# Expert biases as three bfloat16 parts, picked in one TensorE pass over 96 rows

### What is the reference?

```python
h = h + moe(rms_norm(h, ffn_norm[i]), w_router[i], b_router[i], w_gate[i], b_gate[i],
            w_up[i], b_up[i], w_down[i], b_down[i])
```

### Which lines change?

GpSimd loads the gate and up biases three times (rows 0 to 95), rounds them to bfloat16, subtracts, and rounds the remainder twice more, so that the three parts of a value stand in rows e, 32+e and 64+e; rows 96 to 127 are zero. One bfloat16 matmul pass over all 128 rows then sums the three parts. The bias of the extra rows becomes two steps, each of which starts its accumulation. The loads start once the query and key columns of `Z` and the pooling matrix are no longer read.

```diff
-        bias_gu = Z[:, 0, 0:512]
+        bias_gu = Z[:, 0, 0:1024].bitcast(BF16)
+        bias_rest = Z[:, 0, 2048:4096]
...
-        pick_bias = moe[:, 3432:3432 + CAP]
+        pick_bias = moe[:, 3432:3432 + CAP // 2].bitcast(BF16)
...
+            pool.wait_ge(sem("qk_turned"), 4)
+            pool.wait_ge(sem("pooled"), 1)
+            for part in range(3):
+                for i, name in enumerate(("b_gate", "b_up")):
+                    pool.dma_start(bias_rest[E * part:E * (part + 1), D * i:D * (i + 1)], w[name][0]).then_inc(sem("router_loaded"), 16)
+            pool.memset(bias_gu[3 * E:4 * E, :], 0.0)
+            pool.wait_ge(sem("router_loaded"), 16 * 6)
+            for part in range(3):
+                rows96 = slice(0, E * (3 - part))
+                last = pool.tensor_copy(bias_gu[rows96, :], bias_rest[rows96, :])
+                if part < 2:
+                    step(last)
+                    rows96 = slice(0, E * (2 - part))
+                    step(pool.tensor_tensor(bias_rest[rows96, :], bias_rest[rows96, :], bias_gu[rows96, :], ALU.subtract))
+            last.then_inc(sem("consts"), 1)
+            pool.wait_ge(sem("consts"), 2)
+
             pool.wait_ge(sem("mix_ready"), 4)
-            for dst, src in ((wrt, w["w_router"][0].rearrange("(c p) e -> p c e", p=P)),
-                             (bias_gu[0:E, :], w["b_gate"][0][:, 0:512]),
-                             (bias_gu[E:2 * E, :], w["b_gate"][0][:, 512:1024]),
-                             (bias_gu[2 * E:3 * E, :], w["b_up"][0][:, 0:512]),
-                             (bias_gu[3 * E:4 * E, :], w["b_up"][0][:, 512:1024]),
-                             (bias_dn, w["b_down"][0])):
+            for dst, src in ((wrt, w["w_router"][0].rearrange("(c p) e -> p c e", p=P)), (bias_dn, w["b_down"][0])):
                 pool.dma_start(dst, src).then_inc(sem("router_loaded"), 16)
...
                 def gate_up_bias(q, p):
                     after(pe, k, q, "dve", "picked", p)
                     after(pe, k, q, "dve", "bias", p)
-                    for r in range(4):
-                        rows32 = slice(E * r, E * (r + 1))
-                        pe.matmul(bank(4 + r // 2)[CAP * (r % 2):CAP * (r % 2 + 1)], pick_bias[rows32, :], bias_gu[rows32, :],
-                                  start=True, stop=True, skip_group_check=True)
+                    for i in range(2):
+                        halves(bank(4 + i), pick_bias[:, :], lambda j: bias_gu[:, D * i + 512 * j:D * i + 512 * (j + 1)], True)
...
-                    def x_bias(r):
-
-                        if r:
-                            pe.wait_ge(sem("x_pe"), X_PE[f"bias{r - 1}"])
-                        rows32 = slice(E * r, E * (r + 1))
+                    def x_bias(i):
+
                         for t in range(4):
-                            last = pe.matmul(bank(6)[32 * t:32 * (t + 1), P * r:P * (r + 1)], pick_bias[rows32, 0:32],
-                                             bias_gu[rows32, t:512:4], start=False, stop=True, skip_group_check=True)
-                        if r < 3:
-                            last.then_inc(sem("x_pe"), 1)
+                            pe.matmul(bank(6)[32 * t:32 * (t + 1), 256 * i:256 * (i + 1)], pick_bias[:, 0:32],
+                                      bias_gu[:, D * i + t:D * (i + 1):4], start=True, stop=True, skip_group_check=True)
...
                         pe.wait_ge(sem("x_dve"), X_DVE["picked"])
+                        x_bias(0)
                         x_gate_up(0).then_inc(freed(0), 1)
-                        x_bias(0)
-                        x_gate_up(1, range(2))
-                        x_bias(1)
-                        x_gate_up(1, range(2, 4)).then_inc(freed(1), 1)
+                        x_gate_up(1).then_inc(freed(1), 1)
                         gate_up_slot(2, 0, filled)
+                        x_bias(1)
                         x_gate_up(2).then_inc(freed(2), 1)
-                        x_bias(2)
                         gate_up_slot(3, 0, filled).then_inc(sem("x_pe"), 1)
-                        x_gate_up(3, range(2))
-                        x_bias(3)
-                        x_gate_up(3, range(2, 4)).then_inc(freed(3), 1)
+                        x_gate_up(3).then_inc(freed(3), 1)
```

More of the change, by code:

```diff
@@ L164, in two_blocks @@
         ORDER, RANK_OF_EXTRA, NO_RANK = 34, 68, ROUNDS[0] * E
-        X_PE = {name: n + 1 for n, name in enumerate(("gathered", "turned", "gate", "bias0", "bias1", "bias2", "up", "hid", "down", "back"))}
+        X_PE = {name: n + 1 for n, name in enumerate(("gathered", "turned", "gate", "up", "hid", "down", "back"))}
         X_DVE = {name: n + 1 for n, name in enumerate(("one_hot", "picked", "min", "clip", "prod", "hidden", "gated"))}
@@ L933, in experts @@
                 dve.wait_ge(sem("logits"), k + 1)
-                dve.wait_ge(sem("router_loaded"), 16 * (6, 8)[k])
+                dve.wait_ge(sem("router_loaded"), 16 * (8, 10)[k])
                 for a in range(TT):
@@ L1363, in _ @@
                 tt(v, v, hnorm[:, None, :].broadcast_to([P, 4, P]), ALU.mult).then_inc(sem("g_silu"), 1)
-            dve.wait_ge(sem("consts"), 2)
+            dve.wait_ge(sem("consts"), 3)
             dve.wait_ge(sem("chosen_A"), 2)
@@ L1560, in experts @@
                 turn_h(k, 3)
-                pe.wait_ge(sem("router_loaded"), 16 * (6, 8)[k])
+                pe.wait_ge(sem("router_loaded"), 16 * (8, 10)[k])
                 wr, width = (wrt, wrt2)[k], P // STRIPS[k]
@@ L1622, in halves @@
                     return last
+                if k == 0:
+                    pe.wait_ge(sem("consts"), 2)
                 def gate_up_bias(q, p):
@@ L1757, in chained, with x_gate_up @@
                         down(q, p, *main(p, 0))
-                    def x_gate_up(s, chunks=range(4)):
+                    def x_gate_up(s):
                         v, out = slot(s, 4, 1024), 256 * (s // 2)
-                        for c in chunks:
+                        for c in range(4):
                             cc = 4 * (s % 2) + c
@@ L1766, in x_gate_up @@
                                 last = pe.matmul(bank(6)[32 * t:32 * (t + 1), out:out + 256], x_picked[:, 32 * chunk:32 * (chunk + 1)],
-                                                 v[:, c, t:1024:4], start=cc == 0, stop=True, skip_group_check=True)
+                                                 v[:, c, t:1024:4], start=False, stop=True, skip_group_check=True)
                         return last
-                    def x_bias(r):
-                        if r:
-                            pe.wait_ge(sem("x_pe"), X_PE[f"bias{r - 1}"])
-                        rows32 = slice(E * r, E * (r + 1))
+                    def x_bias(i):
                         for t in range(4):
-                            last = pe.matmul(bank(6)[32 * t:32 * (t + 1), P * r:P * (r + 1)], pick_bias[rows32, 0:32],
-                                             bias_gu[rows32, t:512:4], start=False, stop=True, skip_group_check=True)
-                        if r < 3:
-                            last.then_inc(sem("x_pe"), 1)
+                            pe.matmul(bank(6)[32 * t:32 * (t + 1), 256 * i:256 * (i + 1)], pick_bias[:, 0:32],
+                                      bias_gu[:, D * i + t:D * (i + 1):4], start=True, stop=True, skip_group_check=True)
                     def chained_with_extra(p):
@@ L1797, in chained_with_extra @@
                         pe.wait_ge(sem("x_dve"), X_DVE["picked"])
+                        x_bias(0)
                         x_gate_up(0).then_inc(freed(0), 1)
-                        x_bias(0)
-                        x_gate_up(1, range(2))
+                        x_gate_up(1).then_inc(freed(1), 1)
+                        gate_up_slot(2, 0, filled)
                         x_bias(1)
-                        x_gate_up(1, range(2, 4)).then_inc(freed(1), 1)
-                        gate_up_slot(2, 0, filled)
                         x_gate_up(2).then_inc(freed(2), 1)
-                        x_bias(2)
                         gate_up_slot(3, 0, filled).then_inc(sem("x_pe"), 1)
-                        x_gate_up(3, range(2))
-                        x_bias(3)
-                        x_gate_up(3, range(2, 4)).then_inc(freed(3), 1)
+                        x_gate_up(3).then_inc(freed(3), 1)
                         scatter(q, p - 1)
```

### What did one profiled run look like?

How to read it: one execution, slowest core, us unless ns; L and a number is a source line. 1 busy time by engine, 2 the same in 40 slices (tenths; PEclk the granted TensorE clock), 3 DMA queues, 4 the chain that set the end, 5 groups by cost and what they waited for, 6 DMA issues and landing times.

```text
span 1812.1 us, 28778 instructions
## 1 busy us (share of the span) xinstructions
PE 1701.0 (94%) x12185; PEld 772.9 (43%) x12185; DVE 394.8 (22%) x946; ACT 248.5 (14%) x528; POOL 28.0 (2%) x107
## 2 busy tenths in 40 slices
PE   8999999999999999999999999999999888888887
PEld 4543333333333323333333336656456555555554
DVE  3542112121212111112111122432331111111111
ACT  2311111110211101000000012031011111111111
POOL 3020000000000000000000000000000000000000
PEclk9999999999999999999999999999999999999999
DMA  9549999999999997999999995321278999999997
GB/s 315 206 169 430 428 428 428 428 428 428 427 428 428 428 420 321 429 428 429 429 429 428 428 381 186 139 93 47 96 279 373 429 428 428 428 428 428 428 429 300
DMA packets 72727, 655.25 MB, mean 362 GB/s; under 512 B 13184, under 2 KB 14992, under 8 KB 35440
## 3 DMA queue, kind: packets, MB, share of 16 engines
q1 hardware_dynamic: 69936, 651.91, 86.6%
q0 software_dynamic: 528, 1.98, 0.4%
q10 hardware_dynamic: 2224, 0.79, 0.2%
HBM read 653.62 MB, written 1.05 MB: 361 GB/s over the span
## 4 chain that ended last, share of the span: by engine, by line
PE 63%; DMA 34%; DVE 2%; SPq 1%; issue 1%; ACT 0%; DVEq 0%
PE ps L1620 26%; DMA ring<-in_w_up_experts 18%; DMA ring<-in_w_up 15%; PE ps L1925 6%; PE ps L1985 6%; PE ps L1653 4%; PE ps L1447 3%; PE ps L1605 3%; PE ps L1702 2%; PE ps L1680 2%; PE ps L1515 2%; PE ps L1629 1%; PE ps L1614 1%; PE ps L1766 1%; PE ps L1668 1%; SPq L358 1%
## 5 line engine op out<-in xcount | busy, mean ns | idle before, releaser
L1620 PE MATMUL ps<-ring,Z 128*64 128x512 f32 x3072 | 678.6, 595 | 14.4 <-DMA ring<-in_w_up 13.8
L1620 PEld LDWEIGHTS ps<-ring,Z 128*64 128x64 f32 x3072 | 213.4, 137 | 451.2 <-issue 414.6
L1653 PE MATMUL ps<-ring,Z 128*32 128x128 f32 x4096 | 246.7, 408 | 62.7 <-DMA ring<-in_w_gate_experts 33.1
L1653 PEld LDWEIGHTS ps<-ring,Z 128*32 128x32 f32 x4096 | 147.5, 126 | 152.9 <-DMA ring<-in_w_up_experts 44.3
L1985 PE MATMUL ps<-ring,xT 128*128 128x512 f32 (+1 forms) x256 | 105.7, 567 | 0.0
L1605 PE MATMUL ps<-h,Z 128*32 128x256 f32 (+1 forms) x792 | 102.0, 470 | 0.7 <-DVE Z L991 0.7
L1021 DVE TENSOR_SCALAR Z<-ps 128x512 f32<-128x512 f32 x32 | 22.1, 692 | 355.8 <-PE ps L1620 355.8
L1033 DVE TENSOR_TENSOR Z<-Z,ps 128x128 f32<-128x128 f32 x32 | 9.2, 288 | 294.9 <-ACT Z L585 294.9
L1023 DVE TENSOR_SCALAR Z<-ps 128x512 f32<-128x512 f32 x32 | 22.1, 692 | 229.1 <-PE ps L1620 229.1
L1985 PEld LDWEIGHTS ps<-ring,xT 128*128 128x128 f32 x256 | 47.6, 190 | 48.9 <-issue 48.2
L589 ACT COPY Z<-ps 128x256 f32<-128x256 f32 x64 | 23.8, 372 | 323.5 <-PE ps L1661 323.5
(11 more groups left out here) (418 smaller groups left out, 1162.6 us busy)
## 6 DMA issues: line engine op xcount, KB each, us to landing
ring<-in_w_gate SPq DMA_DIRECT2D x64, 2048.0 KB, 18.9
ring<-in_w_up SPq DMA_DIRECT2D x64, 2048.0 KB, 22.0
ring<-in_w_down SPq DMA_DIRECT2D x64, 2048.0 KB, 19.1
ring<-in_w_gate_experts SPq DMA_DIRECT2D x32, 2048.0 KB, 17.0
ring<-in_w_up_experts SPq DMA_DIRECT2D x32, 2048.0 KB, 21.5
ring<-in_w_down_experts SPq DMA_DIRECT2D x32, 2048.0 KB, 13.0
ring<-in_w_in SPq DMA_DIRECT2D x12, 2048.0 KB, 12.6
ring<-in_w_out SPq DMA_DIRECT2D x4, 2048.0 KB, 19.0
```

The lines of the kernel that those rows point to most:

```text
L1620: last = pe.matmul(dst[CAP * j:CAP * (j + 1)], lhsT, rhs(j), start=start, stop=True, skip_group_check=True)
L1653: last = pe.matmul(bank(4)[CAP2 * t:CAP2 * (t + 1), P * s:P * (s + 1)], picked[:, chunk * CAP2:(chunk + 1) * CAP2], v[:, c, t:512:4], star ...
```

### What were the times without the change?

| what | before |
|---|---|
| time, median of 3 runs | 1816.21 us (1814.09 to 1817.25) |
| profiled execution, its own time | 1813.94 us |
| its span | 1812.1 us |
| TensorE busy | 1701.0 us (94%) |
| VectorE, ScalarE, GpSimd busy | 394.8, 248.5, 28.0 us |
| chain that ended last | PE 63%, DMA 34%, DVE 2% |
| HBM read | 653.62 MB, 361 GB/s over the span |
| GB/s in slices 4 to 15 (45.3 us each) | 430 428 428 428 428 428 427 428 428 428 420 321 |
| GB/s in slices 16 to 24 | 429 428 429 429 429 428 428 381 186 |

### What was expected?

Bound by two streams, weight transfers (29.36 us per expert) and TensorE (27.51 us). Savings of 1.4 + 0.6 + 1.4 = 3.4 us, perhaps a little more, gave 1812.6 us, 8 in 10 between 1808.5 and 1817.5.

### Faster or slower?

The kernel needs nearly the same time, 0.16% less.

The changed kernel takes 1812.35 us (median of 20 runs, 1808.97 to 1814.63) against 1815.61 us for the kernel before in the same runs (20 runs, 1811.8 to 1817.25). The ratio is 0.9984, with a 95% interval of 0.9977 to 0.9991, so it is faster: by 3.3 us in the medians, by 1.6 to 4.2 us over the interval. Its profiled execution took 1814.08 us with a span of 1812.2 us, almost the span of the trace of before. That pair of executions does not show the gain in its ends; it has to be read stretch by stretch.

A forecast was written before the change was run, and what follows sets the result against it.

The forecast's parts named there:

- The main cause: Expert loop: weights land every 29.36 us; TensorE savings count only up to the extra expert's down-slot release at 690.80 us.
- The bias pass: TensorE, each expert: eight float32 records of 1.09 us become four bfloat16 matmuls of about 0.46, saving 0.6 us.
- the seven savings ahead of the extra expert: Experts before the extra one: only 0.8 us of slack before the transfers set the pace, so these shrink to 1.4 us.
- The extra rows' steps: Expert with the extra rows: four bias steps of 0.56 us become two of about 0.4, saving 1.4 us.
- a little more if the narrow bias steps run at full rate: Addition to the 3.4 us sum, for the bias steps on TensorE; no separate size given.
- GpSimd's part: Before the experts: loads and five passes between 59 and roughly 90 us, ahead of the router load needed at 114 us.
- the way to slower: GpSimd's five wide passes take far longer or slow VectorE's softmax; about 1821 us, chance of slower 0.10.
- the feared 8 us: In the slower case, router weights land some 8 us after the 114 us at which TensorE needs them.

### Why was the prediction right in the time and off in two terms?

The forecast was 1812.6 us and the measured time is 1812.35. As a gain that is 3.6 us forecast, from the 1816.21 us known then, and 3.3 measured, from 1815.61; the chance of 0.47 for more than 0.2% was the largest that the prediction gave, and by the ratio the gain is 0.16%.

**The main cause held.** The kernel is faster because the slots that the expert with the extra rows holds come free 3.9 us earlier, at a point where the transfers stand idle for them. The prediction said that transfers of 29.36 us per expert set the pace and that a TensorE saving counts only ahead of the point where the transfers last wait for TensorE, the release of the extra expert's down slots at 690.80 us. In the 3 us ahead of that release the DMA engines moved nothing in either kernel, and from 3 us behind it 426 and 431 GB/s. Counted from the first bias pass that release came 3.9 us earlier (564.85 and 564.93 us in two traces before, 560.95 and 561.00 in two of the changed kernel), and this is the gain. Behind the release the transfers need 356.3 to 356.6 us to the last up slot in seven of the eight traces, whatever the bias pass of the experts there; the first trace of before, with 357.73, stands alone. With the cheap pass in 9 experts and the extra rows only, the release came at 560.84 us, all of the gain; with the cheap pass in the other 23 and the old steps for the extra rows, at 564.81, none of it.

**The bias pass was sized right.** 0.6 us per expert were forecast, from the rate of the bfloat16 fills; it is 0.58. So was the loss of the seven savings ahead of the extra expert, for which the prediction found only 0.8 us of slack before the last up slot of expert 17: in the changed kernel that expert waits 0.92 and 1.24 us for its up weights, and at the extra expert's own bias pass TensorE is 1.15 us ahead (514.74 us after the first pass, 515.89 before) where 1.4 were forecast.

**The extra rows' steps were mis-sized.** "Four bias steps of 0.56 us become two of about 0.4, which saves 1.4": they take 0.20 each, and the stretch saves 2.15. With bfloat16 for the extra rows alone and nothing else changed in TensorE's work the release came 2.25 us earlier. The rest of the 2.15, some 0.3 us, is in the products that the steps no longer cut in two. The prediction allowed "a little more if the narrow bias steps run at full rate", and set its time 0.2 us below what the sum gives (1816.21 less 3.4 is 1812.8); the steps and products came to 0.75. The sum at the release is therefore 3.9 (1.15 + 0.58 + 2.15) and not 3.4.

**GpSimd's part was taken as free, and is not.** The prediction put the loads and five passes between 59 us and roughly 90 us, ahead of the router load, at no cost; it named a slowed VectorE only as the way to slower. GpSimd waited 14.6 us for the loads, the passes ran until 95.9 us, and while they ran VectorE's operation on eight elements took 2.67 us instead of 0.17 and its 1024-element product 2.49 instead of 1.23. The attention mix, which in the kernel before is ready 3.6 us ahead of TensorE, was held up by 4.0 and 4.8 us in two traces, and the first bias pass starts 0.6 and 1.3 us later after the pooling matmuls (70.99 and 71.73 us, 70.40 before). With the subtractions and later casts left out it was 70.41; with the whole split behind loads that landed some 2 us earlier the hold-up was 3.1 us and cost nothing (70.42). The router weights, whose lateness was the feared 8 us, cost nothing.

So the sum is 3.9 gained less 0.6 to 1.3 lost, 2.6 to 3.3 us, and the median says 3.3. The two errors of the prediction, 0.5 too little gained and 0.6 to 1.3 not charged, nearly cancel, so it is partly luck that the forecast lies within 0.3 us of the median. Over one pair of traces the spans do not show it (1812.1 and 1812.2 us): in the changed kernel's first trace the start up to the pooling matmuls is 1.5 us longer and what follows the last up slot 3.0 us longer, while the stretch from the release to the last up slot is 1.1 shorter; in its second trace the start is 0.1 longer than in the second trace of before, and what follows the last up slot 0.1 shorter.

What stays open: why the two kernels that kept the float32 pass at the end of the expert loop and had the extra rows in bfloat16 show TensorE standing still for 3.13 and 5.16 us behind the experts. In both traces a packet of 0.02 MB on a queue that the profile lists as instruction lies inside the standstill (between 1065.5 and 1066.0 us and between 1068.5 and 1069.0), but one lies between 1067.0 and 1067.5 us in the changed kernel too, which shows no standstill; a late fetch of instructions is a candidate that no run tested. Open is also why the first trace of before needed 1.2 us more from the release to the last up slot.

### What carries over to other kernels?

Where an engine and the transfers have nearly the same period, 18 us of saved work can be worth 4: look for the last place at which the transfers stand idle for a free slot, and count only the savings ahead of it that are not already eaten by a wait for weights. An idle GpSimd does not make work on it free: see which VectorE operations run beside it, and whether someone waits for them. When the expected difference is a few us in 1800, compare stretches between fixed events of two traces of each kernel; the spans of one pair can hide it altogether.

### What did the runs show of the hardware that was not expected?

- A VectorE operation of 0.17 us was held for 2.67 us until a GpSimd subtraction of 4.93 us had ended; a reduction of 1.22 us inside the same subtraction was not. Another operation of that size was held by a GpSimd memset (1.80 us for both, from 64.5 us on, where it took 0.17 before).
- Six bias loads of 128 KB each from GpSimd's queue, issued between 61.4 and 64.5 us, let their first reader start only at 80.95 us, while the sync engine's queue had 2 MB weight loads under way.
- Strided bfloat16 steps of 4 x 256 columns over 128 rows take 0.20 us on TensorE, less than half of the 0.56 us of the float32 steps with 4 x 128 columns over 32 rows.
- The same dense product after the experts took 7.13 us in one execution of the changed kernel and 8.83 in another, at granted clocks of 1.00 (the 2.4 GHz level) and 0.82 (in part at 1.2 GHz) over the same 5 us, behind the same waits of 0.8 and 1.4 us on TensorE.
